# Decoder-layer kernel: prompt attention placed between projection units, keys and values of a head pair in turn, value pages fetched as half pages

## The chip, the cores and the metric

The kernel runs on one core of one Trainium2 chip. The metric is the device time of one execution in microseconds. Before the change it is 2650.62 us, the median of three runs (2646.38 to 2652.23).

## What is computed

One step of a hybrid decoder layer over 544 columns: 512 prompt tokens and 8 sequences with 4 new tokens each. The model width is 2048. The input projection gives 1024 pooling channels and queries, keys and values for 8 heads of 128.

```
proj = rmsnorm(x) @ w_in            # 16 tile pairs: q, k, v (4 each), pooling channels (4)
q, k = rope(q), rope(k)
prompt: p = softmax(q k^T + causal mask); out = p v      # 8 heads, 512 x 512
sample: gate = q . mean(k of a 256-token block); keep 3 of 8 blocks of the 2048 cached tokens
        out = softmax([q k_cached (kept blocks), q k_new]) @ [v_cached, v_new]
x = x + rmsnorm([pooled, attn] @ w_out);  x = x + rmsnorm(ffn(rmsnorm(x)))
```

The cache lies in pages of 128 tokens. A page of all 8 heads is 512 KB for keys and 512 KB for values, and each of the 8 sequences has 16 pages, found through a page table in HBM. So 128 key pages and 128 value pages (67 MB each) are read, beside the weights.

## The kernel before

**Units and groups.** Weights come as units of 256 KB. SyncE loads a unit into one of four raw slots (`load_unit`, L250), ScalarE makes its high part (`split_hi`, L258), VectorE the low part (`split_lo`, L264), and TensorE multiplies it with the activations: 24 matmuls of 272 columns (`group`, L690). Eight units make a group, which gives two 128-row tiles in PSUM `ps`. Groups 0 to 3 are queries, 4 to 7 keys, 8 to 11 values, 12 to 15 the pooling channels. Each engine has its own list of work, in program order, and they meet on semaphores.

**Key and value groups (4 to 11), loops.** Beside each unit SyncE loads two key pages into a ring of four (`load_page`, L303), and TensorE multiplies them with the sample queries (`scores`, L755), one pair of pages behind the unit. The page numbers come from a register load, `sp.load(pg, table[...])` at L325, once in four units: one row of 8 numbers. The scores of a sequence go to `s_all` after each group (L449), and VectorE takes sums and maxima of blocks (`block_stats`).

**Attention stage.** Then, with no units beside it, the prompt attention runs for 32 tiles (8 heads, 4 query blocks): scores (L787 to L789), row maximum (L1057), exponential (L499), scaling (L1115), transposes (L841), copy (L519), product with values (L810) for each head, and store (L504). The block choice and the exponentials of the sample queries (L486) and their transposes (L799) run in it too. Keys and values of all heads stay in SBUF until then.

**Pooling groups (12 to 15).** SyncE loads value pages beside the units: a round is four pages (of four sequences), 512 KB each, in two sets of four slots. There are 32 rounds, one per unit. The numbers are fetched by a register load for two rounds, four rows of two numbers each:

```
def load_round(i, r):
    if r % 2 == 0:
        sp.load(pg, by_half[4 * i:4 * i + 4, r // 8, r % 8:r % 8 + 2])      # L335
    for s in range(4):
        sp.wait_ge(page_used, ...)
        sp.dma_start(..., vcache[page])                                     # L339
```

TensorE multiplies a round with the probabilities after the unit (`values`, L866): 8 matmuls of 512 columns. After the last round come `own_rows` (L877) and the products with the new values (L885), the pool products, the output projection, and the channel mixer, a loop of 11 chunks that takes the rest of the time.

Of the kernel before, what the change touches and what calls it, by code (L numbers as in the profile page):

```python
# [26 lines left out]
P = 128  # L27
# [7 lines left out]
NH = 8  # L35
# [42 lines left out]
UNITS = 4 * (Q_FF + NCH * Q_CH)  # L78


def build(nc, xT, units, kcache, vcache, table, gains, pool_hist, conv_par, rope_tab, consts,
          yT, kT_out, vT_out, ext_out, tail_out):
    with ExitStack() as ctx:
# [17 lines left out]
        kT = reg1[:, NH * NT:2 * NH * NT].rearrange("p (h n) -> p h n", h=NH)  # L101
        ext = reg1[:, NH * NT:R1].rearrange("p (t n) -> p t n", t=NH)
        prob = reg1[:, 2 * NH * NT:2 * NH * NT + 1024].rearrange("p (s n) -> p s n", s=2)
# [8 lines left out]
        v_tok = reg2[:, 4096:8192].rearrange("p (h t d) -> p h t d", h=NH, t=4)  # L112
        pages = reg2[:, 8192:12288].rearrange("p (s n) -> p s n", s=RING)
        pages_odd = reg2[:, 4096:8192].rearrange("p (s n) -> p s n", s=RING)
        v_new = reg2[0:HC, 12288:R2].rearrange("p (b d) -> p b d", b=DB)

        o_all = reg2[:, 0:2 * NH * P].rearrange("p (a n) -> p a n", a=2)
# [8 lines left out]
        probT = scratch[:, :, :].rearrange("p a n -> p (a n)")[:, 0:4 * SEQ].rearrange("p (k n) -> p k n", k=4)  # L126
# [24 lines left out]
        v_dec = sb("v_dec", [P, DB, HC])  # L151
        gate4 = sb("gate4", [P, DB, 2])
# [38 lines left out]
        odd_loaded = [sem(f"odd_loaded{i}") for i in range(RING)]  # L191
# [52 lines left out]
        def load_unit(sp, q, k, first=False):  # L244

            if not first:
                sp.wait_ge(lo_ready, 4 * q + k - RING + 1)
            u = 4 * q + k
            src = units[u] if isinstance(u, int) else units[bass.ds(u, 1)].rearrange("a p n -> p (a n)")
            sp.dma_start(w_raw[:, k % RING].rearrange("p a n -> p (a n)"), src).then_inc(w_loaded[k % RING], 16)  # L250
# [41 lines left out]
        def _(sp):  # L292
# [5 lines left out]
            def load_page(cache, slot, reg, used):  # L298

                if used is not None:  # L300
                    sp.wait_ge(page_used, used)
                i = sp.snap(reg, min_val=0, max_val=N_PHYS - 1)
                sp.dma_start(pages[:, slot], cache[bass.ds(i, 1)].rearrange("a p n -> p (a n)"))\  # L303
                    .then_inc(page_loaded[slot], 16)
# [17 lines left out]
            with sp.Fori(4, 12) as g:  # L322
                for u in range(8):
                    if u % 4 == 0:
                        sp.load(pg, table[bass.ds(2 * g - 8 + u // 4, 1), :])  # L325
                    load_unit(sp, 2 * g, u + RING)
                    for i in (2 * u, 2 * u + 1):
                        load_page(kcache, i % RING, pg[2 * (i % 4) + i // 4 % 2], 16 * g - 64 + i + 1)

            by_half = table.rearrange("(b a) p -> b a p", a=2)  # L330

            def load_round(i, r):

                if r % 2 == 0:
                    sp.load(pg, by_half[4 * i:4 * i + 4, r // 8, r % 8:r % 8 + 2])  # L335
                for s in range(4):
                    sp.wait_ge(page_used, RING + DB * PAGES - 8 + max(4 * (16 * i + r), 4) + 2 * (s // 2 + 1))
                    page = sp.snap(pg[2 * s + r % 2], min_val=0, max_val=N_PHYS - 1)
                    sp.dma_start((pages_odd if r % 2 else pages)[:, s],  # L339
                                 vcache[bass.ds(page, 1)].rearrange("a p n -> p (a n)"))                        .then_inc((odd_loaded if r % 2 else page_loaded)[s], 16)  # L340

            load_round(0, 0)
            sp.wait_ge(pa_out, NH)
            for i in range(2):
                for r in range(PAGES):
                    load_unit(sp, 4 * i + 24, r + RING)
                    if r + 1 < PAGES:
                        load_round(i, r + 1)
                    elif i == 0:
                        load_round(1, 0)  # L350
# [26 lines left out]
        def _(act):  # L377
# [61 lines left out]
            def load_q(b):  # L439

                act.wait_ge(page_used, 16 * b + RING)
                src = qT[:, :, bass.ds(b * DL + SEQ, DL)]
                act.activation(q_blk[:, :].rearrange("p (h l) -> p h l", h=NH)[:, :, 0:DL], src, ACT.Copy)\
                    .then_inc(q_ready, 1)

            def store_scores(b):

                act.wait_ge(page_used, 16 * b + 16 + RING)
                act.activation(s_all[:, bass.ds(b, 1)].rearrange("p a n -> p (a n)"), ps_a[:, 0, :], ACT.Copy)\  # L449
                    .then_inc(scores_out, 1)  # L450

            def kv_group(g):
                load_q(g - 4)
                for u in range(8):
                    split_hi(act, 2 * g, u + LEAD)
# [5 lines left out]
            with act.Fori(4, 8) as g:  # L461
                kv_group(g)
                store_scores(g - 4)
                copy_heads(kT, 4, g)
            with act.Fori(8, 12) as g:
                kv_group(g)
                for mt in range(2):

                    act.wait_ge(st_ready, 2 * g + mt + 1)
                    act.activation(v_dec[:, :, bass.ds((2 * g - 16 + mt) * DL, DL)],  # L470
                                   stage[:, mt, SEQ:NT].rearrange("p (b l) -> p b l", b=DB), ACT.Copy)\
                        .then_inc(st_copied, 1)
                store_scores(g - 4)
                for mt in range(2):

                    act.wait_ge(vt_done, 2 * g - 15 + mt)
                    act.activation(v_tok[:, bass.ds(2 * g - 16 + mt, 1)].rearrange("p a t d -> p (a t d)"),
                                   ps_b[:, mt, :], ACT.Copy).then_inc(vt_out, 1)
# [13 lines left out]
            act.wait_ge(st_free, 2 * 8 + 2)  # L492

            def exps(t):
                n = (t % 4 + 1) * P
                act.wait_ge(pa_max, t + 1)
                if t >= 2:
                    act.wait_ge(pa_trans, t - 1)
                act.activation(prob[:, t % 2, 0:n], ps_a[:, t % 2, 0:n], ACT.Exp, scale=SCALE,  # L499
                               bias=col[:, t % 2:t % 2 + 1], accum_out=col[:, 2 + t % 2:3 + t % 2]).then_inc(pa_exp, 1)  # L500

            def prompt_store(h):
                act.wait_ge(pa_out, h + 1)
                act.activation(qT[:, h, 0:SEQ], ps[:, 0, h % 2, :], ACT.Copy).then_inc(pa_stored, 1)  # L504

            exps(0)

            act.wait_ge(pe_s, 2)
            act.activation(v_new.rearrange("p (a b) d -> p a (b d)", a=2), ps[0:HC, 1], ACT.Copy).then_inc(new_out, 1)
            for t in range(4 * NH):  # L510
                h, qi = divmod(t, 4)
                n = (qi + 1) * P
                if t + 1 < 4 * NH and (qi != 1 or h == 0):
                    exps(t + 1)
                act.wait_ge(pa_trans, t + 1)
                if qi == 0 and h:
                    exps(t + 2)
                    prompt_store(h - 1)
                act.activation(probT[:, 0:qi + 1, qi * P:(qi + 1) * P],  # L519
                               ps_b[:, t % 2, 0:n].rearrange("p (k n) -> p k n", k=qi + 1), ACT.Copy)\  # L520
                    .then_inc(pa_copied, 1)
                if qi == 1:
                    decode_exp(h)
            prompt_store(NH - 1)
            act.wait_ge(pe_s, 3)
            act.activation(p_newT.rearrange("p b n -> p (b n)"), ps_a[0:HC, 0, 0:DB * HC], ACT.Copy)\
                .then_inc(new_out, 1)


            act.wait_ge(pt_out, DB)  # L530
            act.wait_ge(dve_s, 3)

            for i in range(2):
                for u in range(16):
                    split_hi(act, 4 * i + 2 * 12, u + LEAD)
                act.wait_ge(page_used, 64 * i + 64 + 128 + RING)
                act.activation(o_all[:, i], (ps_a, ps_b)[i][:, :, :].rearrange("p a n -> p (a n)"), ACT.Copy,
                               scale=rinv4[:, i:i + 1]).then_inc(pv_out, 1)

            def pool_hi(j):  # L540
                act.wait_ge(pooled, j + 1)
                if j == 0:
                    act.wait_ge(page_used, 2 * DB * PAGES + RING)
# [22 lines left out]
            act.activation(act_hi[:, 0:NH, SEQ:NT], ps_a[:, 0, 0:DB * HC].rearrange("p (h n) -> p h n", h=NH),  # L566
# [105 lines left out]
        def _(pe):  # L672
# [69 lines left out]
            def scores(g):  # L742

                b = g - 4

                def pair(n):
                    r, s = n // 2, 2 * (n % 2)
                    for i in range(2):
                        pe.wait_ge(page_loaded[s + i], (b * 4 + r + 1) * 16)
# [825 lines left out]
```

## Time and profile before

| | |
|---|---|
| median of three runs | 2650.62 us |
| the profiled execution: time | 2647.35 us |
| its span, first to last instruction | 2645.7 us |
| TensorE busy | 2515.9 us, 95% |
| VectorE, ScalarE, GpSimd busy | 1144.4, 685.3, 121.9 us |
| HBM read | 334.32 MB |
| mean granted TensorE clock | 0.982 |

The three stages that are spoken of lie at 104 to 441 us (key and value groups), 441 to 531 us (attention stage) and 533 to 764 us (pooling groups with the value pages). A profile slice is 66.1 us. SPq is SyncE's instruction stream, whose register loads and transfer issues aren't counted as busy time.

### The profile page before, as it was taken

What the parts mean: (1) busy time and instruction counts of PE and PEld (TensorE: products, weight loads), DVE (VectorE), ACT (ScalarE), POOL (GpSimd) and SP (SyncE); (2) the same over time, 40 slices, a digit from 0 to 9 for tenths busy, and PEclk for the clock granted to TensorE, in tenths of its full rate; (3) what the DMA queues carried; (4) which work ended last, traced back from release to release, by engine and by line L of the source; (5) the groups of instructions that cost most, each with busy time, mean ns of one, the idle gap of its engine ahead of it and who ended that gap; (6) DMA issues with size and microseconds to landing.
All of it is one profiled execution on the core that took longest, in us unless ns stands there. A gap on an engine that the chain in (4) does not pass through costs nothing.

```text
span 2645.7 us, 52729 instructions
## 1 busy us (share of the span) xinstructions
PE 2515.9 (95%) x20432; PEld 2390.7 (90%) x20432; DVE 1144.4 (43%) x1834; ACT 685.3 (26%) x1188; POOL 121.9 (5%) x265
## 2 busy tenths in 40 slices
PE   8999998788899978999999999999999999999993
PEld 8999997555579977999999999999999999999993
DVE  7532313512253349543444344434444444434357
ACT  5211112511022224322222222222222222222231
POOL 3000000000000005000000000000000000000002
PEclk9999998999999999999999999999999999999996
DMA  4477775088864321223323222332223222322231
GB/s 166 134 266 279 273 263 208 1 305 335 325 237 158 89 69 56 88 80 95 88 87 87 87 87 87 87 87 87 87 79 95 87 87 79 95 87 87 80 100 73
DMA packets 146625, 347.36 MB, mean 131 GB/s; under 512 B 16608, under 2 KB 16608, under 8 KB 146048
## 3 DMA queue, kind: packets, MB, share of 16 engines
q1 hardware_dynamic: 144480, 338.35, 39.2%
q0 software_dynamic: 2080, 8.14, 0.8%
q8 instruction: 42, 0.69, 0.1%
q14 instruction: 23, 0.19, 0.0%
HBM read 334.32 MB, written 12.10 MB: 131 GB/s over the span
## 4 chain that ended last, share of the span: by engine, by line
PE 85%; SPq 5%; DVE 5%; DMA 2%; issue 1%; DVEq 1%; ACT 1%; POOL 0%; ACTq 0%; POOLq 0%
PE ps_acc L713 30%; PE ps_acc L690 15%; PE ps_a L713 15%; PE ps_b L713 15%; PE ps_a L755 4%; SPq L335 3%; DMA region<-vcache 1%; SPq L339 1%; PE ps_a L690 1%; PE ps_b L690 1%; PE ps_acc L810 1%; PE ps_b L866 1%; DVE act_lo L964 1%; DMA w_raw<-units 1%; DMA region<-kcache 1%
## 5 line engine op out<-in xcount | busy, mean ns | idle before, releaser
L264 DVE TENSOR_TENSOR w_lo<-w_raw,w_hi 128x512 fp32r<-128x512 f32 x724 | 500.6, 703 | 1140.5 <-ACT w_hi L258 1135.5
L258 ACT ACTIVATE w_hi<-w_raw 128x512 fp32r<-128x512 f32 x724 | 445.1, 628 | 1416.9 <-PE ps_acc L713 471.4
L713 PE MATMUL ps_acc<-act_hi,w_hi 128*128 128x272 f32 x1472 | 308.8, 291 | 32.8 <-DVE act_lo L964 17.8
L713 PE MATMUL ps_acc<-act_lo,w_hi 128*128 128x272 f32 x1472 | 307.1, 290 | 0.0
L713 PE MATMUL ps_acc<-act_hi,w_lo 128*128 128x272 f32 x1472 | 305.3, 289 | 0.0
L690 PE MATMUL ps_acc<-act_hi,w_hi 128*128 128x272 f32 x1280 | 273.8, 295 | 1.6 <-DVE scratch L975 1.1
L713 PEld LDWEIGHTS ps_acc<-act_hi,w_hi 128*128 128x128 f32 x1472 | 232.9, 190 | 35.6 <-issue 20.8
L690 PE MATMUL ps_acc<-act_hi,w_lo 128*128 128x272 f32 x1280 | 264.6, 288 | 0.0
L690 PE MATMUL ps_acc<-act_lo,w_hi 128*128 128x272 f32 x1280 | 264.0, 288 | 0.0
L690 PEld LDWEIGHTS ps_acc<-act_hi,w_hi 128*128 128x128 f32 x1280 | 199.8, 188 | 38.4 <-issue 31.5
L713 PEld LDWEIGHTS ps_acc<-act_hi,w_lo 128*128 128x128 f32 x1472 | 233.8, 190 | 0.0
L713 PEld LDWEIGHTS ps_acc<-act_lo,w_hi 128*128 128x128 f32 x1472 | 233.5, 190 | 0.0
L690 PEld LDWEIGHTS ps_acc<-act_lo,w_hi 128*128 128x128 f32 x1280 | 201.1, 189 | 0.0
L690 PEld LDWEIGHTS ps_acc<-act_hi,w_lo 128*128 128x128 f32 x1280 | 199.9, 189 | 0.0
L713 PE MATMUL ps_a<-act_hi,w_hi 128*128 128x272 f32 x736 | 153.4, 290 | 0.0
L713 PE MATMUL ps_b<-act_lo,w_hi 128*128 128x272 f32 x736 | 152.7, 288 | 0.0
L713 PE MATMUL ps_a<-act_lo,w_hi 128*128 128x272 f32 x736 | 152.4, 288 | 0.0
L713 PE MATMUL ps_b<-act_hi,w_lo 128*128 128x272 f32 x736 | 152.0, 288 | 0.0
L713 PE MATMUL ps_b<-act_hi,w_hi 128*128 128x272 f32 x736 | 151.7, 288 | 0.0
L713 PE MATMUL ps_a<-act_hi,w_lo 128*128 128x272 f32 x736 | 151.3, 286 | 0.0
L713 PE MATMUL ps_acc<-f_hi,w_hi 128*128 128x272 f32 x704 | 145.6, 288 | 0.0
L713 PE MATMUL ps_acc<-f_lo,w_hi 128*128 128x272 f32 x704 | 145.3, 288 | 0.0
(213 smaller groups left out, 3727.4 us busy)
## 6 DMA issues: line engine op xcount, KB each, us to landing
w_raw<-units SPq DMA_DIRECT2D x724, 256.0 KB, 2.6
region<-kcache SPq DMA_DIRECT2D x128, 512.0 KB, 4.6
region<-vcache SPq DMA_DIRECT2D x128, 512.0 KB, 7.1
region<-xT SPq DMA_DIRECT2D x8, 544.0 KB, 6.7
region<-xT SPq DMA_DIRECT2D x4, 1088.0 KB, 8.4
yT<-region SPq DMA_DIRECT2D x8, 544.0 KB, 2.7
ext_out<-region POOLq DMA_DIRECT2D x8, 339.5 KB, 3.5
kT_out<-scratch POOLq DMA_DIRECT2D x8, 272.0 KB, 6.9
```

Source lines behind the costliest of these rows:

```text
L258: act.activation(w_hi[:, s], w_raw[:, s], ACT.Copy).then_inc(hi_ready, 1)
L264: dve.tensor_tensor(w_lo[:, s], w_raw[:, s], w_hi[:, s].bitcast(F32), ALU.subtract).then_inc(lo_ready, 1)
L335: sp.load(pg, by_half[4 * i:4 * i + 4, r // 8, r % 8:r % 8 + 2])
L339: sp.dma_start((pages_odd if r % 2 else pages)[:, s], vcache[bass.ds(page, 1)].rearrange("a p n -> p (a n)")) .then_inc((odd_loaded if r % ...
L690: mm = pe.matmul(banks(mt, odd)[:, n, 0:HN], w[:, s, i, cols], half(a[:, kt], n), start=kt == 0 and w is w_hi and a is hi, stop=kt == 2 * ...
L713: mm = pe.matmul(banks(mt, odd)[:, n, 0:HN], w[:, s, i, cols], half(a[:, kt], n), start=kt == 0 and w is w_hi and a is hi, stop=kt == 2 * ...
L755: mm = pe.matmul(ps_a[quad * HC:(quad + 1) * HC, 0, r * P:(r + 1) * P], q_blk[:, h * HC:(h + 1) * HC], pages[:, quad, h * P:(h + 1) * P], ...
L810: mm = pe.matmul(ps[:, 0, h % 2, kj * P:SEQ], v_tok[:, h, kj], probT[:, kj, kj * P:SEQ], start=kj == 0, stop=kj == 3)
L866: mm = pe.matmul(o[s * HC:(s + 1) * HC, n, :], s_all[:, 4 * i + s, c:c + HC], v_pages[:, s, n * 512:(n + 1) * 512], start=k == 0, stop=k = ...
L964: dve.scalar_tensor_tensor(act_lo[:, kt], src[:, kt], g[:, kt:kt + 1], act_hi[:, kt].bitcast(F32), ALU.mult, ALU.subtract).then_inc(act_re ...
```

## The change

Groups 4 to 15 become one row of 96 steps, `p` from 0 to 95, with all loops unrolled. A step is a unit and what stands beside it.

- The groups' order becomes k, v, k, v, ...: `unit_source` maps the units. Keys and values are held for two head pairs only (`kTs`, `v_toks`).
- The 64 pairs of key pages are used in steps 1 to 56, eight pairs in seven steps, from a ring of eight page slots instead of four (`load_pair`). There are still 16 register loads for them, a row of 8 numbers each.
- Prompt attention tiles are spread out: tile `t` has its slot at step 16 + 2t up to step 62, and one per step from 65 to 73 (`slot_at`). In a slot TensorE does the values of tile t-1, the transposes of tile t, the scores of tile t+1. There is one PSUM bank for scores, one for transposes, one for the output.
- The block choice of the sample queries stands in steps 58 to 60, the exponentials in 61 to 68, the transposes back in 62 to 65 and 74 to 77.
- A value round is now four half pages (512 of a page's 1024 columns, 256 KB, rows of 2 KB): 64 rounds instead of 32, in steps 66 to 95, two or three in a step. The first four are loaded ahead of step 61. TensorE does a round with 4 matmuls of 512 columns in four column quarters. The scaled results leave in four parts, and `own_rows(0)` moves to step 82.
- On GpSimd the same 16 stores of keys and values are issued in the new order, and the load of the pooling history waits for `dve_s` 2 instead of the whole prompt attention.

```diff
+TILES = 4 * NH
+WEAVE = 96
+P_NEW = 58
+P_V = 66
+def unit_source(n):
+    if not 32 <= n < 96:
+        return n
+    s, u = divmod(n - 32, 8)
+    return 8 * (4 + s // 2 + 4 * (s % 2)) + u
+def pairs_at(p):
+    if not 1 <= p <= 56:
+        return ()
+    b, x = divmod(p - 1, 7)
+    return tuple(8 * b + n for n in ((x,), (3, 4), (x + 1,))[(x >= 3) + (x > 3)])
+def slot_at(p):
+    if 16 <= p <= 62 and p % 2 == 0:
+        return (p - 16) // 2
+    return p - 41 if 65 <= p <= 73 else None
+def rounds_at(p):
+    return range(64 * (p - P_V) // 30, 64 * (p - P_V + 1) // 30) if P_V <= p < WEAVE else ()
...
-        pages = reg2[:, 8192:12288].rearrange("p (s n) -> p s n", s=RING)
-        pages_odd = reg2[:, 4096:8192].rearrange("p (s n) -> p s n", s=RING)
+        pages = reg2[:, 4096:12288].rearrange("p (s n) -> p s n", s=8)
+        halves = reg2[:, 4096:12288].rearrange("p (s n) -> p s n", s=16)
...
+            def load_pair(m):
+                b, n = divmod(m, 8)
+                if n % 4 == 0:
+                    sp.load(pg, table[2 * b + n // 4:2 * b + n // 4 + 1, :])
+                if m >= 4:
+                    sp.wait_ge(page_used, m - 3)
+                for i in (2 * n, 2 * n + 1):
+                    page = sp.snap(pg[2 * (i % 4) + i // 4 % 2], min_val=0, max_val=N_PHYS - 1)
+                    sp.dma_start(pages[:, i % 8], kcache[bass.ds(page, 1)].rearrange("a p n -> p (a n)"))\
+                        .then_inc(page_loaded[m % 4], 16)
+            def load_round(R):
+                i, n, r = R // 32, R // 16 % 2, R % 16
+                if r % 2 == 0:
+                    sp.load(pg, by_half[4 * i:4 * i + 4, r // 8, r % 8:r % 8 + 2])
+                sp.wait_ge(page_used, 61 + R)
+                for q in range(4):
+                    page = sp.snap(pg[2 * q + r % 2], min_val=0, max_val=N_PHYS - 1)
+                    sp.dma_start(halves[:, 4 * (R % 4) + q],
+                                 vcache[bass.ds(page, 1), :, n * 512:(n + 1) * 512].rearrange("a p n -> p (a n)"))\
+                        .then_inc(page_loaded[R % 4], 16)
...
+            for p in range(WEAVE):
+                load_unit(sp, 8, p + RING)
+                for m in pairs_at(p + 1):
+                    load_pair(m)
+                if p == 60:
+                    for R in range(4):
+                        load_round(R)
+                for R in rounds_at(p + 1):
+                    if R >= 4:
+                        load_round(R)
...
+            def values(R):          # TensorE
+                f, r = divmod(R, 16)
+                i, n = divmod(f, 2)
+                c = HC * (8 * (r // 8) + 4 * (r % 2) + r % 8 // 2)
...
+                pe.wait_ge(page_loaded[R % 4], 512 + 64 * (R // 4 + 1))
+                for q in range(4):
+                    mm = pe.matmul(ps_a[q * HC:(q + 1) * HC, f % 2, :], s_all[:, 4 * i + q, c:c + HC],
+                                   halves[:, 4 * (R % 4) + q, :], start=r == 0, stop=r == PAGES - 1)
+                mm.then_inc(page_used, 1)
...
+                if t is not None:   # TensorE, in a step with a slot
+                    if t:
+                        prompt_values(t - 1)
+                    if t < TILES:
+                        prompt_transposes(t)
+                    if t + 1 < TILES:
+                        prompt_scores(t + 1)
...
+            for G in range(4, 16):
+                group(G, 2 * G, 8, act_hi, act_lo, after=lambda u, G=G: beside(8 * G - 32 + u), prev=2 if G == 4 else 1)
...
+            for p in range(WEAVE):   # VectorE
+                s, u = divmod(p, 8)
+                split_lo(dve, 8, p + LEAD)
+                if s in (1, 3, 5, 7) and u == 0:
+                    rope(1)
...
+                if t is not None and t < TILES:
+                    row_norm(t)
+                if s < 8 and u == 7:
+                    to_stages(4 + s, s % 2)
+                    if s % 2 == 0:
+                        rope(0)
...
+                if t is not None and t + 1 < TILES:
+                    row_max(t + 1)
```

## Rows read from the trace of the kernel before

**Rows 1.** The page: busy tenths in 40 slices, TensorE, DMA and GB/s
```profile
PE   8999998788899978999999999999999999999993
DMA  4477775088864321223323222332223222322231
GB/s 166 134 266 279 273 263 208 1 305 335 325 237 158 89 69 56 88 80 95 88 87 87 87 87 87 87 87 87 87 79 95 87 87 79 95 87 87 80 100 73
```

**Rows 2.** Windows by stage; the last columns are clock, DMA share and GB/s
```profile
104.00:441.20 337.20, 332.50 (x3648) 310.61 (x3647) 94.79 (x148) 56.29 (x105) 8.82 (x16) 0.99 0.75 262
441.20:530.60 89.40, 67.22 (x377) 51.22 (x378) 48.97 (x173) 47.71 (x156) 0.00 (x0) 0.90 0.07 24
533.00:764.00 231.00, 206.88 (x1279) 124.17 (x1277) 54.06 (x93) 20.66 (x33) 5.16 (x14) 0.99 0.89 333
```

**Rows 3.** Chain that ended last, 541 to 764 us, shares by line
```profile
by line: SPq L335 35.9%; DMA region<-vcache 16.1%; SPq L339 13.5%; PE ps_acc L690 8.6%; PE ps_b L866 8.0%; issue 5.6%; PE ps_a L866 4.9%; DMA w_raw<-units 4.4%; SPq L250 3.6%; SPq L338 1.5%; DVE w_lo L264 0.6%; ACT w_hi L258 0.6%; ACT regio
```

**Rows 4.** SyncE's register loads by line: ns min/median/max, first and last start
```profile
L325 SPq TENSOR_LOAD <-table_ptr x16: 1322/2464/3137, 99.1 to 414.9; - x16
L325 SPq TENSOR_LOAD <-table x16: 873/880/1078, 100.6 to 417.5; - x16
...
L335 SPq TENSOR_LOAD <-table_ptr x16: 1782/3218/5765, 435.3 to 740.5; - x16
L335 SPq TENSOR_LOAD <-table x16: 3304/4808/6502, 437.6 to 744.0; - x16
```

**Rows 5.** SyncE's timeline, 572 to 592 us: start, us, issues
```profile
572.69 1.91 SPq L339 DMA_DIRECT2D region<-vcache  x4
574.65 0.43 SPq L250 DMA_DIRECT2D w_raw<-units  x1
575.28 2.08 SPq L339 DMA_DIRECT2D region<-vcache  x4
577.40 0.45 SPq L250 DMA_DIRECT2D w_raw<-units  x1
586.15 1.98 SPq L339 DMA_DIRECT2D region<-vcache  x4
```

**Rows 6.** From issue to landing of the value pages (L339)
```profile
DMA to landing us min/median/max: 3.5/7.1/11.1
```

**Rows 7.** Windows of three table loads (columns as in rows 2)
```profile
437.64:441.09 3.45, 3.32 (x61) 2.89 (x55) 0.32 (x1) 0.23 (x1) 0.62 (x2) 1.00 0.60 246
594.85:601.35 6.50, 5.08 (x34) 3.56 (x36) 0.69 (x1) 0.63 (x1) 0.00 (x0) 1.00 1.01 398
626.70:630.45 3.75, 3.75 (x28) 2.49 (x28) 0.00 (x0) 0.00 (x0) 0.00 (x0) 1.00 0.64 251
```

**Rows 8.** Chain, pieces in order of time: start, us, what
```profile
171.70 3.20 PE ps_acc L690 x24
174.90 1.87 PE ps_a L755 x32
...
761.50 2.59 PE ps_b L866 x16
764.09 1.89 PE ps_a L877 x16
765.98 1.90 PE ps_a L885 x16
```

**Rows 9.** TensorE's timeline, the first matmuls of group 4
```profile
108.66 0.41 PE L690 MATMUL ps_acc<-act_hi,w_hi 128*128 128x272 f32 x2
```

**Rows 10.** Groups of instructions by form, 100 to 800 us
```profile
L776 PE MATMUL ps_b<-cst,scratch 128*128 128x128 f32 x32 | 4.4, 280 | 0.0
...
L981 DVE STREAM_SHUFFLE scratch<-scratch 32x544 f32<-32x544 f32 x10 | 7.6, 765 | 0.1
L986 DVE TENSOR_TENSOR scratch<-scratch 32x544 f32<-32x544 f32 x10 | 7.1, 714 | 0.7
```

**Rows 11.** Window at the start, units and pieces of x in turn
```profile
10.00:16.00 6.00, 6.00 (x45) 6.00 (x43) 4.42 (x6) 4.20 (x7) 1.91 (x2) 1.00 1.03 404
```

## The prediction on record

> **What bounds the kernel now.** I read the page's slices first. TensorE is at nine tenths nearly everywhere, so only places where it is lower can give time back. The DMA line shows the other thing: slice 7 (463 to 529 us) moves 1 GB/s, and the slices behind it 305 to 335 GB/s, by far the highest of the kernel [rows 1]. That is the attention stage with idle transfers, followed by the value pages. The change wants to put one over the other.
>
> The windows by stage give the sizes [rows 2]. The key and value groups take 337 us with TensorE busy 332.5: TensorE bounds them. The attention stage takes 89.4 us with 67.2 busy. The pooling groups take 231 us with TensorE busy 206.9 and a DMA share of 0.89. One would call this last stage bound by the transfers. The chain of waits says otherwise: of its time 35.9% is SyncE's register load at L335, 13.5% and 3.6% its issues of page and unit transfers, and only 16.1% waiting for value pages to land [rows 3]. So I looked at that load by line. It is two instructions, a load of the table's pointer (median 3.2 us) and of the numbers (median 4.8 us), and nothing is issued while they run [rows 4]. The timeline of SyncE shows the beat: four pages, a unit, four pages, a unit in 5.2 us, then 8.3 us of nothing until the next four pages [rows 5]. Sixteen such beats make the 231 us (14.4 each). SyncE's instruction stream sets the pace there, and the transfers follow with small holes.
>
> **What the change does to SyncE (the largest term).** A value round keeps four transfers, but each is half a page. So there are 64 rounds and 256 issues where there were 32 and 128. And the condition on the register load is still "every second round": 32 loads where there were 16. Two rounds carry now half the bytes for one load.
>
> Price of a load, bounds first. The least that the rows show is 1.32 us for a pointer and 3.30 for a table of four rows, together 4.6 [rows 4]. (The 0.88 us at L325 is for one row of 8 numbers and isn't the form used here.) The medians at L335 add up to 8.0 us. The table load follows the traffic: 3.45 and 3.75 us while 246 and 251 GB/s move, 6.50 while 398 do [rows 7]. In the new beat eight half pages and a unit, 2.4 MB, are followed by a load, which comes to some 207 GB/s, so I take the table at 3.6 us. For the pointer I take 2.6, between the medians 2.46 of L325 and 3.2 of L335, nearer to the first, since fewer bytes stand ahead of it than at L335 now. Sum 6.2 us, and 0.3 for what stands between load, load and first issue.
>
> Price of the issues: four in 1.91 to 2.08 us and a unit 0.45 with its wait [rows 5], so eight and one make 4.7 us. The beat is 6.2 + 0.3 + 4.7 = 11.2 us for two half rounds. Low end 4.6 + 0.3 + 4.7 = 9.6. High end: the old beat of 14.4 less one unit's issue, 13.9.
>
> Rounds 0 to 3 are loaded ahead. Round 4 waits until TensorE has used round 0 at step 66; its register load is done before that wait and costs nothing, and its pair takes 4.2 us. The other 29 pairs take 29 x 11.2 = 325 us. Then the last half pages land (3.5 us, the least landing of a value page [rows 6]) and TensorE does its last rounds (1.3 us). So the last value round ends 4.2 + 325 + 4.8 = 334 us after step 66. Nothing else comes near: TensorE's share of a step is 3.2 us for the unit and, for 2.13 half rounds, half of the 2.59 us that a whole one took [rows 8], together 6.0 us of SyncE's 11.9. If the granted clock falls to 1.2 GHz in the lulls, as it did for part of the attention stage (mean 0.90 [rows 2]), it is about 12 us, just level with the beat. The slots of tiles 24 to 31, the transposes back and the pooling sums lie in these steps and are covered by SyncE's beat; without that cover the slots would cost 8 x 1.9 us and the hand-overs.
>
> Half pages are also rows of 2 KB instead of 4 KB. At the start, where units (2 KB rows) and x pieces (4.25 KB rows) alternate, 404 GB/s move, against 398 with whole pages between the units [rows 7, 11]. So I cost the shorter rows at nothing; the cover is again SyncE's beat. At 400 GB/s the 70 MB of the steps would need 176 us.
>
> **What it does up to step 66.** Group 4 starts at 108.7 us and doesn't move [rows 9]. TensorE's work from there, step by step: 67 units at 3.20 us, 214.4; 64 page pairs at 1.87 us, 119.7 [rows 8]. Attention: the stage had 67.2 us of TensorE [rows 2], of which I take off some 6.5 for the transposes and products of the samples; the rest is 1.9 us for each of 32 tiles. Tiles 0 to 25 are begun by step 66: 26 x 1.9 = 49. The value transposes (4.4 us for all heads [rows 10], before inside the 337 us), four transposes back and the new scores: 7. Sum 390 us. This is where the change gains: the same work took until 531 us before, with idle TensorE in the attention stage.
>
> Stalls in it: in most steps what a slot needs (norm of tile t by VectorE, copy by ScalarE) was started two steps, about 10 us, earlier. Not behind key groups: VectorE then stages two tiles, and `rope` takes about 3 us per tile (shuffle 0.77, three operations of 0.71 [rows 10]). `rope(1)` stands ahead of the norm that TensorE waits for: some 3 us, three times. The block choice in steps 58 to 60 may hold TensorE for a few more, and the 16 issues and two loads for rounds 0 to 3 hold the units behind them on SyncE for some 21 us, less than the four slots give. I take 15 us for all, bounds 0 and 60 (the latter: the hand-overs cost nearly what they cost in the old stage, 89.4 less 67.2, more than twice over, since a tile now has one bank for its scores and not two). The deeper key ring can take away waits for key pages, but TensorE was busy 332.5 of 337 us [rows 2], so that is 4 us at most, and the 390 hold none of them.
>
> Step 66 ends at 108.7 + 390 + 15 = 514 us. The last value round ends at 514 + 334 = 848 us; before it was 764.1 [rows 8]. Behind it `own_rows(0)` and the new-value products no longer follow, 3.8 us, but the last scaled copy is exposed: 3 us gained. From there on nothing differs: the copies of `qT` to `act_hi` need step 92 and hide in the last beats, GpSimd's history load and stores carry the same bytes, the channel mixer is untouched.
>
> Difference: 848 - 764 - 3 = +81 us. The profiled execution took 2647.35 us with a span of 2645.7; it lies 3.3 us below the median 2650.62. On the median the forecast is 2732 us.
>
> **A rule against the rows.** The table load of four rows takes 3.3 us even with light traffic, the pointer 1.3 at least [rows 4]. The Trainium skill, DMA: Bandwidth & Descriptors, section Latency and other measured facts, puts the floor of a register load at about 600 ns. By it two loads would be 1.2 us, the beat 1.2 + 0.3 + 4.7 = 6.2, and the last round would end at 514 + 4 + 180 + 5 = 703 us: an estimate of 2587 us, faster. No load of this kernel is that short.
>
> **The rivals.**
> - The loads don't shorten with the traffic. For it: a pointer load of 5.8 us occurs [rows 4], and no row ties the pointer's part to the traffic. The beat is 13.9 us, 29 x 2.7 = 78 us more: 2810 us.
> - The loads become cheap and the stage faster (the other side). Place: L335's successor. With a load of L the last round ends at 514 + 9 + 29 x (L + 5.0). That equals the old 767 when L is 3.4 us. Below that the kernel is faster; at 1.9 us, say, the stage takes 209 us and the time is about 2607. Against it: 4.6 us is the least that the two parts show, each at its own best [rows 4].
> - The hand-overs in the slots stall TensorE for 60 us and not 15. For it: the old attention stage had 22 us idle with two banks. Against it: two steps between slots. It gives 2777 us.
> - No effect: L about 3.4 us, between the cases. There is no row for it.
>
> **How the numbers follow.** My forecast's case (loads of 5.4 to 7.2 us, stalls up to 30) 0.6; loads as long as before 0.14; large stalls 0.13; cheap loads, ending faster by over 0.2%, 0.08; near 3.4 us, same, 0.02; something else, slower, 0.03. A measurement of this kernel can tell a change from none at about 0.2%, 5 us. So faster 0.08, same 0.02, slower 0.90. The range: low end from the beat of 9.6 us (29 x 1.6 = 46 us less), 2686, lowered to 2680 for stalls of less than 15; the high end 2810 holds the long loads, and the large stalls lie inside. 2680 to 2810.
>
> **What would show it.** In the new profile: TENSOR_LOAD by the line of the value rounds 32 times each, the table near 3.6 us, the sum of both near 6.2. SyncE's timeline with beats of 11.2 us. Two to three slices of the old stage's kind now longer: DMA near 210 GB/s where 305 to 335 stood, TensorE at five tenths, a granted clock below 1 at times. The first value round at about 510 us, the last at 848. TensorE up to step 66 at nine tenths, no slice at 1 GB/s. The chain there names SyncE's load with over half of its time. Wrong it would be if the loads fell under 3.4 us, or if a step waited on ScalarE or VectorE longer than on SyncE.

## The result, and the profile after

The changed kernel takes 2706.39 us (median of four runs, 2704.14 to 2707.82) against 2648.5 us for the kernel before in the same comparison: a ratio of 1.0212, 95% interval 1.0200 to 1.0224. It is 58 us slower; forecast were 2732 us and a range of 2680 to 2810. The profiled execution took 2707.82 us with a span of 2706.0.

The page's slices, as in [rows 1] (67.7 us each now):

```profile
PE   8999999866668997899999999999999999999993
DMA  4587775566665331233223323223322233232331
GB/s 164 177 297 256 246 263 173 179 222 229 222 223 189 88 88 55 71 90 90 85 82 92 88 86 87 87 82 93 86 88 87 80 93 89 86 88 86 85 95 74
```

The slice with idle transfers is gone, and so are the fast ones behind it. Where 305 to 335 GB/s stood, four slices show 222 to 229, and TensorE has fallen to six tenths in them.

Windows of the two parts of the row of steps, up to the first value round and from its end to the last one (columns as in [rows 2]):

```profile
108.70:496.50 387.80, 377.60 (x4053) 355.23 (x4052) 132.41 (x282) 94.43 (x232) 9.34 (x17) 0.99 0.69 242
498.40:826.00 327.60, 220.55 (x1353) 142.85 (x1349) 66.98 (x138) 32.48 (x74) 6.84 (x17) 0.80 0.68 224
```

The first part is TensorE's: busy 377.6 of 387.8 us. In the second TensorE is busy two thirds of the time at a mean granted clock of 0.80, and the transfers move 224 GB/s at a share of 0.68. Neither sets the pace. The chain of waits from 500 to 825 us, shares by line, beside [rows 3], names what does:

```profile
by line: SPq L360 46.7%; SPq L364 24.5%; issue 9.5%; DMA region<-vcache 6.5%; SPq L363 3.2%; SPq L294 3.0%; PE ps_acc L748 2.5%; PE ps_a L889 2.5%; PE ps_b L854 0.3%; DVE w_lo L308 0.2%; DVE rinv L1185 0.1%; DVE col L1108 0.1%; DVE tot L117
```

L360 is the register load of the value rounds, L364 the issue of a half page. The load was 35.9% of this chain before and is 46.7% of a longer one. SyncE's register loads by line, as in [rows 4] (ns min/median/max):

```profile
L346 SPq TENSOR_LOAD <-table_ptr x16: 820/2626/3437, 102.8 to 403.0; - x16
L346 SPq TENSOR_LOAD <-table x16: 872/885/1465, 104.1 to 405.7; - x16
...
L360 SPq TENSOR_LOAD <-table_ptr x32: 1212/2560/3586, 449.3 to 807.2; - x32
L360 SPq TENSOR_LOAD <-table x32: 3136/3202/4585, 450.6 to 810.9; - x32
```

Thirty-two where there were sixteen. One beat, as pieces of the chain (start, us, what):

```profile
502.01 0.52 SPq L294
502.53 0.04 issue
502.57 2.64 SPq L360
505.24 0.04 SPq L360
505.31 3.16 SPq L360
508.49 0.04 SPq L363
508.54 0.04 issue
508.64 0.33 SPq L364
```

and in SyncE's own timeline, where only issues are shown, as in [rows 5]:

```profile
616.77 1.93 SPq L364 DMA_DIRECT2D region<-vcache  x4
618.76 0.42 SPq L294 DMA_DIRECT2D w_raw<-units  x1
619.39 9.93 SPq L364 DMA_DIRECT2D region<-vcache  x8
629.37 0.42 SPq L294 DMA_DIRECT2D w_raw<-units  x1
```

The entry of 9.93 us is four issues, a load in the middle that the view merges over, and four issues. From the load at 502.6 to the last at 807.2 there are 28 beats of 10.88 us. In all this time SyncE waited for another engine once, for 1.3 us: its list of work is full.

The end of the chain there (start, us, what), beside [rows 8]:

```profile
823.98 1.98 PE ps_a L889 x8
825.98 0.70 ACT region L554
826.72 3.61 PE ps_b L951 x16
...
835.00 3.25 PE ps_acc L748 x24
```

The last value round ends at 826.0 us; before it was 764.1. The pool product at 835.0 us stood at 774.7 before, and from it to the end both kernels take 1871.0 us, so nothing changed behind it.

### The profile page after: what moved, and what is told of

Same layout as the page of the kernel before. It is cut to its first block, busy times and chain, and to the rows that moved or that the text cites. A ratio compares the mean times of both kernels' runs of the same rounds, so it can differ in the third digit from the quotient of the medians.

```text
span 2706.0 us, 52528 instructions
## 1 busy us (share of the span) xinstructions
PE 2508.7 (93%) x20528; PEld 2403.0 (89%) x20528; DVE 1142.7 (42%) x1834; ACT 686.3 (25%) x1198; POOL 120.8 (4%) x265
## 3 DMA queue, kind: packets, MB, share of 16 engines
q8 instruction: 63, 1.03, 0.2%
## 4 chain that ended last, share of the span: by engine, by line
PE 82%; SPq 9%; DVE 4%; issue 2%; DMA 1%; DVEq 1%; ACT 0%; POOL 0%; POOLq 0%; ACTq 0%
PE ps_acc L771 30%; PE ps_acc L748 15%; PE ps_a L771 15%; PE ps_b L771 14%; SPq L360 6%; PE ps_a L810 4%; SPq L364 3%; PE ps_a L748 1%; PE ps_b L748 1%; DMA region<-vcache 1%; PE ps_b L854 1%; DVE act_lo L1036 1%; DVE w_lo L308 1%; DVE region L1467 0%; DMA w_raw<-units 0%
## 5 line engine op out<-in xcount | busy, mean ns | idle before, releaser
L771 PE MATMUL ps_acc<-act_hi,w_hi 128*128 128x272 f32 x1472 | 308.6, 291 | 33.9 <-DVE act_lo L1036 19.0
L771 PE MATMUL ps_acc<-act_lo,w_hi 128*128 128x272 f32 x1472 | 307.2, 290 | 0.0
L771 PE MATMUL ps_acc<-act_hi,w_lo 128*128 128x272 f32 x1472 | 305.3, 289 | 0.0
L748 PE MATMUL ps_acc<-act_hi,w_hi 128*128 128x272 f32 x1280 | 283.4, 304 | 3.2 <-DVE region L1210 1.9
L748 PE MATMUL ps_acc<-act_lo,w_hi 128*128 128x272 f32 x1280 | 271.7, 295 | 0.0
L748 PE MATMUL ps_acc<-act_hi,w_lo 128*128 128x272 f32 x1280 | 270.9, 294 | 0.0
L771 PEld LDWEIGHTS ps_acc<-act_hi,w_hi 128*128 128x128 f32 x1472 | 232.7, 190 | 36.6 <-issue 22.1
L748 PEld LDWEIGHTS ps_acc<-act_hi,w_hi 128*128 128x128 f32 x1280 | 209.5, 197 | 29.8 <-issue 26.5
L771 PEld LDWEIGHTS ps_acc<-act_hi,w_lo 128*128 128x128 f32 x1472 | 233.9, 190 | 0.0
L771 PEld LDWEIGHTS ps_acc<-act_lo,w_hi 128*128 128x128 f32 x1472 | 233.5, 190 | 0.0
L748 PEld LDWEIGHTS ps_acc<-act_lo,w_hi 128*128 128x128 f32 x1280 | 209.4, 196 | 0.0
L748 PEld LDWEIGHTS ps_acc<-act_hi,w_lo 128*128 128x128 f32 x1280 | 207.0, 195 | 0.0
L889 PE MATMUL ps_a<-region 128*32 128x512 f32 x512 | 86.1, 758 | 105.1 <-DMA region<-vcache 105.1
```

The source lines that it names most:

```text
L748: mm = pe.matmul(banks(mt, odd)[:, n, 0:HN], w[:, s, i, cols], half(a[:, kt], n), start=kt == 0 and w is w_hi and a is hi, stop=kt == 2 * ...
L771: mm = pe.matmul(banks(mt, odd)[:, n, 0:HN], w[:, s, i, cols], half(a[:, kt], n), start=kt == 0 and w is w_hi and a is hi, stop=kt == 2 * ...
L889: mm = pe.matmul(ps_a[q * HC:(q + 1) * HC, f % 2, :], s_all[:, 4 * i + q, c:c + HC], halves[:, 4 * (R % 4) + q, :], start=r == 0, stop=r = ...
```

## The experiments

Two theories were on record before each run. **A**: SyncE's register loads and issues set the pace from step 66 on. **B**: the half pages, or the new place of the work, cost by themselves, and the loads only fill time that is spent waiting anyway. In e1, e3, e4, e7, e8 and e10 the loads bring the same numbers in another form or more often; e2, e6 and e9 leave out the choice of pages, so that every round reads the pages of the first pair. Most runs change only the loads and leave the number and size of the transfers alone. Medians are of four or five runs, each beside runs of the kernel before (2646.8, 2648.2 and 2650.6 us in the three comparisons).

| run | kernel | what differs | median us | ratio to before, 95% |
|---|---|---|---|---|
| e1 | changed | one row of 8 numbers | 2633.82 | 0.9943 (0.9921 to 0.9964) |
| e2 | changed | a single load, no choice of pages | 2579.18 | 0.9745 (0.9720 to 0.9770) |
| e3 | changed | load written twice | 2733.02 | 1.0322 (1.0296 to 1.0348) |
| e4 | before | one row of 8 numbers | 2622.32 | 0.9913 (0.9886 to 0.9941) |
| e5 | before | half pages alone | 2762.51 | 1.0427 (1.0406 to 1.0449) |
| e6 | before | a single load, no choice of pages | 2614.48 | 0.9870 (0.9853 to 0.9888) |
| e7 | changed | 32 numbers in a load | 2588.07 | 0.9770 (0.9752 to 0.9788) |
| e8 | changed | load in every half round | 2838.12 | 1.0717 (1.0693 to 1.0740) |
| e9 | before | half pages, a single load, no choice of pages | 2623.04 | 0.9894 (0.9872 to 0.9916) |
| e10 | before | 32 numbers in a load | 2616.60 | 0.9874 (0.9853 to 0.9895) |

**e1, one row.** The table gets 16 more rows, in which the 8 numbers of two rounds stand side by side.

```diff
-                    sp.load(pg, by_half[4 * i:4 * i + 4, r // 8, r % 8:r % 8 + 2])
+                    sp.load(pg, table[16 + 8 * i + r // 2:17 + 8 * i + r // 2, :])
```

> The changed kernel with the page numbers of two value rounds laid out as one row of 8 in HBM; nothing else differs. Theory A, SyncE's register loads set the pace from step 66 on: the table load falls from 3.2 to about 0.9 us, the beat of two half rounds from 10.9 to 8.6 us, 29 beats give 67 us back: 2639 us. Theory B, the half pages themselves set it (twice the transfers, rows of 2 KB, a slower TensorE clock) and the loads only fill time spent waiting anyway: within 10 us of 2706.

2633.82 us, 72.6 less than the changed kernel and below the kernel before. The loads in its trace:

```profile
L359 SPq TENSOR_LOAD <-table_ptr x32: 966/2179/3350, 450.2 to 735.2; - x32
...
L359 SPq TENSOR_LOAD <-table x32: 872/883/1830, 451.6 to 738.6; - x32
```

The table load takes 0.88 us, and the pointer too is 0.38 us shorter; 29 x (2.32 + 0.38) is 78 us, where 72.6 were measured. No page transfer differs, so B can't account for it.

**e2, a single load.**

```diff
-                if r % 2 == 0:
+                if R == 0:
                     sp.load(pg, by_half[4 * i:4 * i + 4, r // 8, r % 8:r % 8 + 2])
```

> The changed kernel with a single register load for all value rounds; it leaves out the choice of pages (every round reads the pages of the first pair), the bytes and transfers are the same. Theory A: the beat becomes the larger of SyncE's 4.7 us of issues, the transfers' 5.9 us (2.36 MB at 400 GB/s) and TensorE's 5.6 us, so 6 us, 29 x 4.9 = 142 us back: 2565 us. Theory B: above 2680 us.

2579.18 us, 127 less than the changed kernel where 142 were expected. B falls. The window shows what comes next:

```profile
500.00:690.00 190.00, 166.53 (x1268) 114.52 (x1267) 57.15 (x116) 29.62 (x63) 5.77 (x15) 0.96 1.02 364
```

A DMA share of 1.02: the transfers bind, but at 364 GB/s and not at the 400 of the estimate. The 2.36 MB of a beat then take 6.5 us and not 6, which over 29 beats is 14 of the missing 15 us. e9 looks at the rate.

**e3, the load twice.**

```diff
                     sp.load(pg, by_half[4 * i:4 * i + 4, r // 8, r % 8:r % 8 + 2])
+                    if R >= 4:
+                        sp.load(pg, by_half[4 * i:4 * i + 4, r // 8, r % 8:r % 8 + 2])
```

> The changed kernel with every register load of the value rounds from round 4 on done twice. Theory A: each adds 2.5 + 3.2 us and a gap to the beat, 29 x 5.9 = 171 us more: 2877 us. Theory B: less than 60 us more.

Only 26.6 us more than the changed kernel. Taken as it stands that speaks for B, but the trace shows that the dose wasn't given:

```profile
L360 SPq TENSOR_LOAD <-table_ptr x32: 1232/2328/3809, 450.2 to 832.8; - x32
...
L360 SPq TENSOR_LOAD <-table x2: 3231/3544/3856, 451.4 to 461.4; - x2
...
L362 SPq TENSOR_LOAD <-table_ptr x30: 814/858/1143, 489.4 to 836.2; - x30
L362 SPq TENSOR_LOAD <-table x30: 3136/3201/4127, 490.3 to 837.6; - x30
```

The first table load, whose numbers nobody used, was dropped when the program was compiled (2 at L360 where 32 are written). What was added is 30 pointer loads of 0.86 us, or 26 us: all of it is seen in the time. And a pointer load with no transfer issued just ahead of it takes 0.86 us, where the one behind the issues takes 2.33.

**e4, the kernel before with one row.** The same edit as e1.

> The kernel before with the same one-row layout of page numbers. Theory A, SyncE sets the pace there too: the beat of two whole rounds falls from 14.4 us to where the transfers bound it, 4.7 MB at 400 GB/s or 11.8 us, 15 beats: about 38 us faster, 2611 us. Theory B, the transfers set it and the loads are hidden: within 8 us of the kernel before.

2622.32 us, 24.5 less (at the ratio, 0.9% with an interval of 0.6 to 1.1%). SyncE's loads did hold up the kernel before. It is less than the 38 expected. Some 4 us of that are missing without any loads too (e6, below: 34). For the rest, under the fuller traffic here a row takes a median of 1.70 us, not 0.9, and the loads still have 10.5% of the chain from 541 to 740 us; that this is all of it isn't shown.

**e5, half pages alone.** The core of the edit, in the kernel before:

```diff
+            def load_half(R):
+                i, n, r = R // 32, R // 16 % 2, R % 16
+                if r % 2 == 0:
+                    sp.load(pg, by_half[4 * i:4 * i + 4, r // 8, r % 8:r % 8 + 2])
+                sp.wait_ge(page_used, RING + DB * PAGES + 2 * max(R - 3, 0))
+                for s in range(4):
...
+                                 vcache[bass.ds(page, 1), :, n * 512:(n + 1) * 512].rearrange("a p n -> p (a n)"))\
...
+            for j in range(32):
+                load_unit(sp, 24, j + RING)
+                if j < 31:
+                    load_half(2 * j + 2)
+                    load_half(2 * j + 3)
```

> The kernel before with the value pages as half pages alone: 64 rounds of four half pages, two beside each pooling unit, a register load for two of them; groups, attention stage and key pages as before. Theory A, SyncE's loads and issues set the pace of half pages wherever they stand: 31 beats of 10.9 us and a first pair loaded ahead, some 345 us where 231 stood: about 2762 us. Then the other part of the change, attention between the units, is worth some 55 us. Theory B, the new place of the work costs (TensorE's hand-overs and clock): under 2680 us.

2762.51 us. The half pages alone cost 114 us, and the changed kernel, which has them too, is 56 us faster than this one. So the change is the sum of a loss and a gain: +114 for half pages with a load in every second round, -56 for the rest of it. The rest is attention between the units above all, but also the deeper key ring and the four rounds loaded ahead; no run parts these. Without the loads it is worth 44 us (e2 against e9). The window of e5:

```profile
531.00:870.00 339.00, 224.40 (x1288) 141.32 (x1287) 55.99 (x96) 22.12 (x35) 5.82 (x16) 0.80 0.69 223
```

Clock, share and GB/s are nearly those of the changed kernel's window (0.80, 0.68, 224), without anything of its new order.

**e6, the kernel before with a single load.**

> The kernel before with a single register load for all value rounds; it leaves out the choice of pages (every round reads the pages of the first rounds), the bytes and transfers are the same. Theory A: transfers set the pace, 4.7 MB at 385 to 400 GB/s or 12 us for two whole rounds and two units: 15 x 2.4 = 36 us back, about 2612 us. That would be 33 us more than the changed kernel with a single load, which is what attention between the units is worth when nothing is lost to register loads. Theory B: no change to the kernel before.

2614.48 us, 34 less. Its window:

```profile
541.00:725.00 184.00, 179.32 (x1210) 116.92 (x1208) 52.25 (x91) 19.91 (x31) 3.23 (x6) 1.00 1.02 399
```

Here TensorE (179.3 of 184) and the transfers (share 1.02) are both full. Without the loads the changed kernel is 35 us ahead of the old one (2579.18 against 2614.48), where with them it is 58 behind.

**e7, 32 numbers in a load.** A version that computes everything: one load for eight half rounds, into 32 registers.

```diff
-            pg = [sp.alloc_register(f"page{i}") for i in range(8)]
+            pg = [sp.alloc_register(f"page{i}") for i in range(32)]
...
-            by_half = table.rearrange("(b a) p -> b a p", a=2)
+            by_load = table.rearrange("(x a) p -> x (a p)", a=4)
...
-                if r % 2 == 0:
-                    sp.load(pg, by_half[4 * i:4 * i + 4, r // 8, r % 8:r % 8 + 2])
+                if r % 8 == 0:
+                    sp.load(pg, by_load[4 + 2 * i + r // 8:5 + 2 * i + r // 8, :])
...
-                    page = sp.snap(pg[2 * q + r % 2], min_val=0, max_val=N_PHYS - 1)
+                    page = sp.snap(pg[8 * (r // 2 % 4) + 2 * q + r % 2], min_val=0, max_val=N_PHYS - 1)
...
+    by_round = table.reshape(2, 4, PAGES // 2, 2).transpose(0, 2, 1, 3).reshape(2 * PAGES // 2, 8)
+    table = np.ascontiguousarray(np.concatenate([table, by_round]))
```

> The changed kernel with 32 page numbers in one register load, one for eight half rounds, out of a row laid out for it; computes everything. Theory A: eight loads where there were 32, a beat of 4.7 + 6.0 / 4 = 6.2 us on SyncE, which the transfers' 7.0 us (as in the run with a single load) cover: 2580 to 2595 us. Theory B: above 2690 us.

2588.07 us, 2.3% less than the kernel before and 118 us less than the changed one. Its loads:

```profile
L360 SPq TENSOR_LOAD <-table_ptr x8: 858/1189/1642, 449.8 to 673.1; - x8
...
L360 SPq TENSOR_LOAD <-table x8: 3268/3632/6071, 451.1 to 674.3; - x8
```

**e8, a load in every half round**, with its numbers used, so that none can drop out.

```diff
-                if r % 2 == 0:
-                    sp.load(pg, by_half[4 * i:4 * i + 4, r // 8, r % 8:r % 8 + 2])
+                if r % 2 == 0 or R >= 4:
+                    sp.load(pg, by_half[4 * i:4 * i + 4, r // 8, r % 8 // 2 * 2:r % 8 // 2 * 2 + 2])
```

> The changed kernel with a register load in every half round from round 4 on, not in every second: 30 more loads, and this time the numbers of each are used, so that none can drop out. Theory A: each costs 2.0 to 2.5 + 3.2 us and 0.3 of gaps, 30 x 5.7 = 171 us more: 2877 us. Theory B: less than 60 us more.

2838.12 us, 131.7 more, 4.4 us for each of 30 loads; 171 were expected. The size was off, not the direction:

```profile
L360 SPq TENSOR_LOAD <-table_ptr x62: 832/1693/2627, 450.4 to 937.8; - x62
L360 SPq TENSOR_LOAD <-table x62: 3131/3287/4242, 451.6 to 940.1; - x62
```

The added table load costs its 3.3 us. The pointer's share grows little, since each of the two now stands behind four or five issues instead of nine and takes 1.7 us instead of 2.6: 2 x 1.7 - 2.6 = 0.8. With 0.3 of gaps that is the 4.4. That the number of issues is the cause of the shorter pointer load is argued, not shown (see the last section).

**e9, half pages with a single load, in the kernel before.**

> The kernel before with half pages and a single register load for all of them (no choice of pages, as in the runs with a single load). What is asked: does the half page itself cost, once the loads are gone? If rows of 2 KB move at 364 GB/s where whole pages moved at 399, as the windows of the two runs with a single load show, the 75 MB of this stage take 207 us where they took 189: about 2614 + 18 = 2632 us. If half pages are free, as the prediction had it: within 6 us of 2614.

2623.04 us, 8.6 more than e6. The two runs belong to different comparisons; by their ratios to the kernel before it is 6 us, and the intervals of the ratios overlap a little. So half pages cost this kernel little once the loads are gone: clearly less than the 18 expected from the rates, hardly more than the 6 of the other case. Its window, up to the same 725 us as that of e6:

```profile
541.00:725.00 184.00, 157.90 (x1147) 102.90 (x1144) 46.36 (x77) 19.28 (x30) 3.25 (x6) 0.94 1.05 383
```

Half pages move 383 GB/s at a share of 1.05 where whole pages moved 399 at 1.02: 4% less in rate, 7% less for the same share. TensorE on the other hand has less to do (157.9 us busy against 179.3). Two half rounds in four column quarters take it 1.92 us,

```profile
496.54 1.92 PE L889 MATMUL ps_a<-region 128*32 128x512 f32 x16
```

(in the changed kernel; the piece of 16 is two half rounds), and a half round by itself 1.07, where a whole round, in two pairs of quarters, took 2.59 [rows 8]. Over 32 rounds that is 15 to 21 us of TensorE. In e6 TensorE was level with the transfers, and here it isn't, so the lower rate costs less in time; this last step is argued, no run changes the one without the other.

**e10, the kernel before with 32 numbers.** The edit of e7.

> The kernel before with 32 page numbers in one register load (one for eight whole rounds, four in all), computes everything. The loads are hidden, as in its run with a single one: 2612 to 2622 us. The changed kernel with the same loads had 2588, so the change is worth 24 to 34 us once its loads are grouped; if the old order were as good without its loads, this run would come within 8 us of 2588.

2616.60 us: the loads are hidden. The changed kernel with the same loads, e7, is 28.5 us faster. The change as a whole, with the cheaper value rounds on TensorE in it, is good for that much; its first form lost it at one line.

## Why the prediction was right

**SyncE's beat, the largest term: right in kind and within 3% in size.** Forecast were 32 loads, a table load of 3.6 us, a pointer of 2.6 and a beat of 11.2. Measured: 32 loads, 3.2 (median), 2.56, and 10.88. Over 29 beats that difference is 9 us. The bounds 9.6 and 13.9 held. The step that the table load shortens with the traffic (4.8 to 3.6 us) went the right way and a little further. e1, e2, e7 and e8 show that the loads are the cause, and e5 that half pages bring it about wherever they stand.

**The work ahead of step 66: too large by 15 us.** 514 us were forecast for the end of the first value rounds; they ran from 496.5 to 498.4. TensorE was busy 377.6 us up to there, where the sum had 390. Some 4 us of that are the key pages: where a step has two pairs they take 3.22 us together, as this piece of the chain shows, and not 3.74, and there are eight such steps.

```profile
170.38 3.22 PE ps_a L810 x64
```

The rest is the attention work: 1.9 us for each tile was taken from the old stage, part of which ran at a lower clock (0.90 in its window, 0.99 now). A tenth of the 49 us would be 5; what else made the tiles cheaper between units isn't shown.

The stalls came to 10.2 us where 15 were taken, but the nearness of the two is partly luck. TensorE's waits in this part are these:

```profile
PE ps_b L843 <- DVE region L1118: 7.6, 2, 6.5
PE ps_a L810 <- issue: 2.3, 1, 2.3
PE ps_acc L748 <- DVE scratch L1047: 0.2, 1, 0.2
```

None stands behind `rope(1)`, which was priced at three times 3 us. The 7.6 us are 1.1 at 461.0 us, behind the block choice, and 6.5 at 470.5 us. From the latter the chain leads back from the transposes over VectorE to a unit that came late:

```profile
468.17 6.73 DMA w_raw<-units
474.92 0.64 ACT w_hi L302
475.58 0.69 DVE w_lo L308
476.43 0.50 DVE region L1118
476.97 1.11 PE ps_b L843 x4
```

and SyncE came late to that unit because of the 16 issues for rounds 0 to 3:

```profile
454.04 14.08 SPq L364 DMA_DIRECT2D region<-vcache  x16
```

The prediction had these issues hold the units behind them for some 21 us and reckoned that the four slots give more. They don't: VectorE's low part of the unit stands ahead of the norm that TensorE waits for.

Group 4 began 1.1 us later than before, at 109.8 us, and not at the same time as forecast.

**The end.** The last half pages landed in 6.0 us, not in 3.5. From the last round to the pool product 9.0 us passed where 10.6 did, a gain of 1.6 and not of 3.

Together: 15.6 us sooner at step 66, 9.3 us less in the beats, some 3 us more in the last landing: 826 instead of 848 us. The forecast of +81 was 60 in the profiles and 58 in the medians. The two larger errors went the same way, so the forecast didn't come out by errors that cancel.

**Half pages at no cost: right here, wrong as a statement about the transfers.** In the changed kernel SyncE's beat covers the shorter rows, as was said. Where the loads are gone they move 7% less per share of the DMA engines (e9, e6). The rows of the start, 404 GB/s at a share of 1.03 with units and x in turn, gave no sign of it, though half of what moved there had rows of 2 KB. So the length of the rows alone may not be the cause. A row of a half page is also every second 2 KB of its page, where a unit and a whole page are read without gaps, and there are twice as many transfers; no run parts these. The half round was also priced at 1.3 us of TensorE, half of the old round's 2.59, and takes 0.96 to 1.07; in the beats this made no difference.

**The rivals.** Loads as long as before: no, 5.8 us and not 8. Cheap loads: no row had shown them, and none came, until the numbers were laid out in a row. The break-even of 3.4 us for a load can be held against e1, which is the changed kernel with 2.18 + 0.88 = 3.06 us. By the prediction's own line, 0.34 us below break-even over 29 beats is 10 us faster than before; measured were 13 (2633.8 against 2646.8). That this is so near is partly luck: the line starts at 514 us, 15.6 too late, and the shorter loads gave back 72.6 us and not the 78 of their medians. Large stalls: no. The Trainium skill's floor of about 600 ns for a register load (DMA: Bandwidth & Descriptors, Latency and other measured facts) isn't contradicted, the shortest here being 0.81 us (e3), but the two instructions that counted took 2.56 and 3.20 us, 4.3 and 5.3 times that.

**The signs.** Most came: 32 loads, the beat, no slice at 1 GB/s, a clock below 1. TensorE stood at six tenths and not at five, the transfers at 222 to 229 GB/s and not near 210, and the load had 46.7% of the chain and not over half.

## What to carry to other kernels

Count what the issuing engine does per byte, not only the bytes: cutting a transfer in two doubles its issues and, where a lookup is tied to the round, its lookups. Before a change puts work over an idle stretch, ask which list of work paces the stretch beside it; here it was SyncE's, before the change and after it, and a DMA share of 0.89 looked like a bound by transfers. A register load in a transfer loop should bring many numbers at once, from one row of HBM. With 32 instead of 8 in a load, that alone turned a kernel that was 2.1% slower into one that is 2.3% faster.

## What the runs showed of the hardware

- The time of a table load doesn't go by the count of its numbers alone. 8 numbers in one row took 0.88 us (e1), 8 in four rows of two 3.20 us (after), 32 in a row 3.63 us (e7). Four short rows cost about as much as 32 numbers in line. No run looked at why.
- The pointer load takes 0.86 us right behind another load (e3, all 30 within 0.81 to 1.14). Behind transfer issues it mostly takes longer, with medians of 1.69 us behind four or five in e8, 2.33 and 2.56 behind nine in e3 and after. But the count of issues doesn't settle it: in e7 the median is 1.19 us, seven of the eight behind nine or more, and at L346 of the changed kernel 2.63 behind three or four. The cause stays open.
- Under fuller traffic the same row load took a median of 1.70 us (e4) and not 0.88.
- Whole value pages moved 399 GB/s at a DMA share of 1.02, half pages (rows of 2 KB, 4 KB apart) 383 at 1.05 (e6, e9, 541 to 725 us).
- Value matmuls in four column quarters at once took 1.92 us for the bytes of a whole round, in two pairs of quarters 2.59 (after, before).
- TensorE's granted clock had a mean of 0.80 while it starved in beats of 10.9 us. This seems to have cost nothing: it was busy 7.3 of the 10.9 us (220.55 us in 327.6) and still waited 105 us for half pages to land.
